# The diagonal of each expert row: built by VectorE in one instruction, one row behind the dot, instead of by two instructions of ScalarE

## The chip, the cores and the metric

One core of a Trainium2 chip runs the whole program in one launch. The metric is device time in microseconds (us), the median of the runs shown. About 0.2% of it (13 us) is the least difference that a measurement of this kernel can tell from none.

## The reference, cut to what matters

Two layers of a trunk. Each ends in a block with product-key experts (PEER) for 640 tokens: per token and per head (8 heads), 16 of 16384 experts are chosen, their rows `u` and `v` (1024 floats each) are gathered, and

```
g = jax.nn.softmax(best, axis=-1)
act = jax.nn.gelu(jnp.einsum('td,thkd->thk', xb, ue), approximate=False)
return jnp.einsum('thk,thkd->td', g * act, ve)
```

So every token needs, for 8 x 16 experts, a dot product with `u`, a gelu, a product with the softmax share, and a weighted sum of the `v` rows. Everything is float32.

## The kernel before, in words

The stage is the function `experts`, called once for each of the two layers. The 640 tokens are 5 blocks of 128 (one token to a partition). A **unit** is one head of one block: 8 x 5 = 40 units in a layer, numbered `n`, with head `h = n // 5` and block `b = n % 5`. A **row** is one of the 16 chosen experts of a unit, numbered `s`: for each of the 128 tokens its own expert. A layer has 640 rows, the program 1280.

What happens to a row, and on which engine:

- **POOL** issues one indirect DMA per row (L1652): 128 pieces of 8 KB, u and v together, 1.05 MB, into one of 8 slots (4 in `ring`, 4 in `early`). Before it reuses a slot it waits for `v_used`, the end of the matmuls of the row 8 before (L1650).
- **VectorE** (DVE) waits for the row's landing and takes the dot of the u half with the token's vector, which stands in PSUM (`ps_h`), into one column of `dot` (L1964). Behind the dot of row s it does part s of choosing the experts of unit n+2 (`choose`, L1661), the shares of unit n+1 at s = 7 (`shares`, L1744), and, in the last three units, pieces of the layer norm that follows (`behind_dot`, L1846). Behind row 15 it adds the sum of the unit before to `y_tok` (`gather_sum`, L1772, L1780).
- **ScalarE** (ACT) takes the gelu of that one column (L2070), multiplies it with the column of `share` into `wgt` (L2074), and multiplies the 128x128 identity with that column into one of 8 diagonals (L2078). In between it copies the next unit's token vectors to PSUM (`rows_of`, L2022, before the gelu of row 15), does the softmax exponentials (`soften`, L2028, at the start of a unit, with a table load before and one behind it), copies queries (L2017) and rounds query weights (L2006).
- **TensorE** (PE) waits for the landing and for `diag_ready`, and adds diagonal times the v half to the unit's sum in PSUM: 2 products of 512 columns, four matmul instructions in the trace (L2127). In its order also stand `ask`, the query projection for the unit three ahead, half of it before row 2 and half before row 5 (L2107, in 22 of the 40 units of a layer), and `score` (L2120) before row 13.

Each engine's order is written out by hand; nothing reorders it. At the head of the stage ScalarE, VectorE and TensorE still prepare the tokens while the first rows are in flight. `shares(0)` stands behind the dot of row 1, after `head_low_of(4)`. ScalarE waits for it in front of the weight of row 0 (L2072). At the tail the last unit's sum is added, gated and normalised for the last block (`gather_sum` to `new_low_of`, L1984 to L1997), one step behind the other.

Of the kernel before, what the change touches and what calls it, by code (L numbers as in the profile page):

```python
# [21 lines left out]
ALU = mybir.AluOpType  # L22
ACT = mybir.ActivationFunctionType
AX = mybir.AxisListType

P = 128
# [15 lines left out]
TOPK = 16  # L42
# [14 lines left out]
def fresh(name):  # L57

    return f"{name}_{next(COUNT)}"
# [1455 lines left out]
def experts(nc, l, T, h_split, h_tok, y_tok, r_tok, norm, early, small, ident, uv_in, ring, middle, x_to, w_next):  # L1515
# [4 lines left out]
    units = NB * PH  # L1520
    with ExitStack() as ctx:
        def sb(name, shape, dt=F32):
            return ctx.enter_context(nc.sbuf_tensor(fresh(name), shape, dt))
# [14 lines left out]
        diag = [carve(1, P) for _ in range(DIAGS)]  # L1538
# [9 lines left out]
        act_v = [sb(f"ex_act{j}", [P, TOPK]) for j in range(2)]  # L1548
        soft = [sb(f"ex_soft{j}", [P, TOPK]) for j in range(2)]
        total = [sb(f"ex_total{j}", [P, 1]) for j in range(2)]  # L1550
        share = [sb(f"ex_share{j}", [P, TOPK]) for j in range(2)]
        wgt = [sb(f"ex_w{j}", [P, TOPK]) for j in range(2)]
        top, top_i = sb("ex_top", [P, 2, TOPK]), sb("ex_topi", [P, 2, TOPK], U32)
        top_f = sb("ex_topf", [P, 2, TOPK])
        best, pos = sb("ex_best", [P, TOPK]), sb("ex_pos", [P, TOPK], U32)
# [17 lines left out]
        def where(n):  # L1573
            return n // NB, n % NB
# [3 lines left out]
            return 3 * h + b // 2  # L1578

        with stage(nc, "ex_in", "ex_wraw", "ex_high", "ex_low", "ex_asked", "ex_turned", "ex_scored", "ex_udone", "ex_vdone", "ex_gelu",  # L1580
                   "ex_wgt", "ex_diagd", "ex_yout", "ex_going", "ex_dve", "ex_routed", "ex_recip", "ex_share", "ex_softd", "ex_centred", "ex_picking", "ex_listed", "ex_rows",
                   "ex_xin", "ex_gatein", "ex_gbin", "ex_vecin", "ex_tail", "ex_var", "ex_root", "ex_xdone", "ex_hdone", "ex_tp", "ex_nhigh",
                   "ex_nlow", "ex_stored", "ex_hroot", "ex_head", "ex_n", "ex_h", "ex_htp", "ex_hhigh", "ex_hlow",
                   "ex_kept", "ex_gfirst") as (block, sems):
            (loaded, raw_in, high_done, low_done, asked, turned, scored, dotted, v_used, gelu_done,
             weighed, diag_ready, y_out, going, dve_steps, routed, recip_done, share_ready, soft_done, centred_done, picking, listed, rows_ready,
             x_in, gate_in, gb_in, vec_in, tail_steps, var_done, root_done, x_done, h_done, transposed, new_high, new_low, stored,
             head_root, head_steps, n_done, n_scaled, h_turned, h_high, h_low, kept, first_gb) = sems
            head_psum = ps_y
# [68 lines left out]
            def _(dve):  # L1658
                V = nc.vector

                def choose(n, part):  # L1661
# [76 lines left out]
                    if part == 15:  # L1738
# [2 lines left out]
                        behind(15)  # L1741
                        V.tensor_scalar(index[n % 4][:], num[:, 0], base[:, bass.ds(l, 1)], None, ALU.add).then_inc(routed, 1)

                def shares(n):  # L1744
                    dve.wait_ge(soft_done, n + 1)
                    if n >= 2:
                        dve.wait_ge(weighed, TOPK * (n - 1))
                    V.reciprocal(total[n % 2][:], total[n % 2][:]).then_inc(recip_done, 1)
                    dve.wait_ge(recip_done, n + 1)
                    V.tensor_scalar(share[n % 2][:], soft[n % 2][:], total[n % 2][:], None, ALU.mult).then_inc(share_ready, 1)  # L1750
# [85 lines left out]
                def modulated_plus(b):  # L1836
                    if goes_on:
                        V.tensor_tensor(h_new[:, b, :], h_new[:, b, :], vec[b // (NB - 1)][:, 0, :], ALU.add).then_inc(h_done, 1)
# [119 lines left out]
                for n in range(units):  # L1958
                    h, b = where(n)
                    dve.wait_ge(rows_ready, n + 1)  # L1960
                    for s in range(TOPK):
                        row = u_row[s % SLOTS]
                        dve.wait_ge(uv_in[s % SLOTS], (l * units + n) * 32 + 16 * (s // SLOTS + 1))
                        V.tensor_tensor_reduce(out=row, in0=row, in1=ps_h[:], scale=1.0, scalar=0.0, op0=ALU.mult,  # L1964
                                               op1=ALU.add, accum_out=dot[n % 2][:, s:s + 1]).then_inc(dotted, 1)
                        if n == 0 and s == 1:
                            head_low_of(4)
                            shares(0)
                        if n + 2 < units:
                            if s == 1:  # L1970
                                choose(n + 2, 0)
                            if s:
                                choose(n + 2, s)
                        if s == 7 and n + 1 < units:
                            shares(n + 1)
                        if n == 0 and s == 9:
                            low(1)
                        if s == 11 and b == NB - 1 and h + 2 < PH:
                            low(h + 2)
                        behind_dot(n, s)  # L1980
                    if 0 < n <= FIRST:
                        gather_sum(n - 1)

                modulated_plus(3)  # L1984
                again_plus(4)
                gather_sum(units - 1)
# [13 lines left out]
            def _(act):  # L2000
# [56 lines left out]
                for n in range(units):  # L2057
                    h, b = where(n)
                    if n + 1 < units:
                        soften(n + 1)  # L2060
                    if n == units - 2:
                        roots(2, 0, 2)
                    if n == units - 1:
                        roots(3, 2, 3)
                    for s in range(TOPK):
                        r, at = TOPK * n + s, slice(s, s + 1)
                        act.wait_ge(dotted, r + 1)
                        if s == TOPK - 1 and n + 1 < units:
                            rows_of(n + 1)
                        act.activation(act_v[n % 2][:, at], dot[n % 2][:, at], ACT.Gelu).then_inc(gelu_done, 1)  # L2070
                        if s == 0:
                            act.wait_ge(share_ready, n + 1)  # L2072
                        act.wait_ge(gelu_done, r + 1)
                        act.activation(wgt[n % 2][:, at], act_v[n % 2][:, at], ACT.Copy, scale=share[n % 2][:, at]).then_inc(weighed, 1)  # L2074
                        act.wait_ge(weighed, r + 1)
                        if r >= DIAGS:
                            act.wait_ge(v_used, r + 1 - DIAGS)
                        act.activation(diag[s % DIAGS], ident[:], ACT.Copy, scale=wgt[n % 2][:, at]).then_inc(diag_ready, 1)  # L2078
                        if s == 9 and n and n + LEAD < units and where(n + LEAD)[1] % 2 == 0:
                            turn(n + LEAD)  # L2080
                        if s == 10 and b == 2 and h + 2 < PH:
                            high(h + 2)
                        if n == units - 2 and s == 8:
                            new_high_of(0)
                        if n == units - 2 and s == 14:
                            new_high_of(1)
                        if n == units - 1 and s == 9:
                            new_high_of(2)
                            roots(4, 3, 4)
# [238 lines left out]
```

## Time and profile before

| | us |
|---|---|
| median of 3 runs | 6549.34 (6547.1 to 6550.38) |
| the profiled execution | 6546.48 |
| its span, first to last instruction | 6544.7 |
| mean granted TensorE clock in it | 0.964 |

Busy share of the span: PE 86%, DVE 61%, ACT 39%, POOL 24%. The expert stages run from about 1600 to 3300 us and from about 4840 us to the end. A view by stretch gives for a stretch the busy time of each engine with its number of instructions, the granted clock of TensorE (1.00 is 2.4 GHz, 0.50 is 1.2 GHz, in between is a mixture of the two levels), the DMA engines' busy share and what they moved. A timeline gives start, duration and instruction, with the idle time before it and what ended that in brackets.

### The profile page before, as it was taken

What the parts mean: (1) busy time and instruction counts of PE and PEld (TensorE: products, weight loads), DVE (VectorE), ACT (ScalarE), POOL (GpSimd) and SP (SyncE); (2) the same over time, 40 slices, a digit from 0 to 9 for tenths busy, and PEclk for the clock granted to TensorE, in tenths of its full rate; (3) what the DMA queues carried; (4) which work ended last, traced back from release to release, by engine and by line L of the source; (5) the groups of instructions that cost most, each with busy time, mean ns of one, the idle gap of its engine ahead of it and who ended that gap; (6) DMA issues with size and microseconds to landing.
All of it is one profiled execution on the core that took longest, in us unless ns stands there. A gap on an engine that the chain in (4) does not pass through costs nothing. (4 is left out here: it accounts for less than half of the span.)

```text
span 6544.7 us, 97658 instructions
## 1 busy us (share of the span) xinstructions
PE 5598.1 (86%) x36912; PEld 3958.8 (60%) x36912; DVE 3986.2 (61%) x8225; ACT 2568.0 (39%) x6060; POOL 1563.4 (24%) x1625
## 2 busy tenths in 40 slices
PE   7988999988888888878788899998978888888886
PEld 6878999778333343433377789997863333343332
DVE  3556244456777776767835562444677777777777
ACT  2654211241444444444426541122424444444444
POOL 0430000001333333333304300000023333333332
PEclk8999999998999999999999999999989999999999
DMA  4011122233999999999930121213149999999998
GB/s 188 5 48 66 65 78 82 101 125 118 410 417 421 416 415 413 413 421 418 415 127 5 48 79 65 78 69 126 60 182 421 421 417 410 419 412 413 413 419 361
DMA packets 240999, 1632.96 MB, mean 250 GB/s; under 512 B 27168, under 2 KB 49120, under 8 KB 64100
## 3 DMA queue, kind: packets, MB, share of 16 engines
q0 software_dynamic: 184320, 1342.26, 49.7%
q1 hardware_dynamic: 56214, 284.46, 11.8%
q8 instruction: 297, 4.87, 0.3%
q14 instruction: 168, 1.38, 0.1%
HBM read 1611.68 MB, written 17.56 MB: 249 GB/s over the span
## 5 line engine op out<-in xcount | busy, mean ns | idle before, releaser
L2127 PE MATMUL ex_ps_y<-ring,peer_small 128*128 128x512 f32 x2560 | 1249.9, 630 | 300.8 <-ACT peer_small L2078 300.1
L2127 PE MATMUL ex_ps_y<-early,peer_small 128*128 128x512 f32 x2560 | 1218.0, 605 | 303.0 <-ACT peer_small L2078 298.8
L2127 PEld LDWEIGHTS ex_ps_y<-ring,peer_small 128*128 128x128 f32 x2560 | 481.5, 199 | 1027.3 <-issue 1025.9
L1964 DVE CUSTOM_DVE_ANT_0 early<-early,ex_ps_h 128x1024 f32<-128x1024 f32 x640 | 781.0, 1220 | 509.4 <-DMA early<-in_peer_uv,ex_index 508.1
L2127 PEld LDWEIGHTS ex_ps_y<-early,peer_small 128*128 128x128 f32 x2560 | 447.8, 189 | 979.9 <-issue 979.2
L1964 DVE CUSTOM_DVE_ANT_0 ring<-ring,ex_ps_h 128x1024 f32<-128x1024 f32 x640 | 780.5, 1220 | 400.1 <-DMA ring<-in_peer_uv,ex_index 391.3
L1652 POOL DMA_INDIRECT ring<-in_peer_uv,ex_index x640 | 625.7, 978 | 1146.4 <-PE ex_ps_y L2127 919.7
L2070 ACT ACTIVATE ex_act<-ex_dot 128x1 f32<-128x1 f32 x1280 | 257.0, 201 | 1592.5 <-DVE ex_dot L1964 1591.6
L1652 POOL DMA_INDIRECT early<-in_peer_uv,ex_index x640 | 606.6, 948 | 1027.6 <-PE ex_ps_y L2127 991.0
L2078 ACT ACTIVATE peer_small<-ident,ex_w 128x128 f32<-128x128 f32 x1280 | 514.1, 402 | 41.8
L2074 ACT ACTIVATE ex_w<-ex_act,ex_share 128x1 f32<-128x1 f32 x1280 | 376.9, 294 | 46.4
L1116 POOL TENSOR_SCALAR ring<-ring 128x2048 f32<-128x2048 f32 x2 | 10.8, 5386 | 1574.4 <-DMA ring<-mod_rows 1574.4
L258 PE MATMUL conv_ps<-h_high,conv_wh 128*128 128x320 f32 x1024 | 316.4, 309 | 9.0 <-DVE conv_wl L156 9.0
L258 PE MATMUL conv_ps<-h_low,conv_wh 128*128 128x320 f32 x1024 | 316.3, 309 | 0.0
L258 PE MATMUL conv_ps<-h_high,conv_wl 128*128 128x320 f32 x1024 | 316.3, 309 | 0.0
L258 PE MATMUL rf_ps<-rf_wh,h_high 128*128 128x256 f32 x960 | 269.2, 280 | 15.2 <-DVE rf_wl L156 15.2
L2107 PE MATMUL ex_ps_q<-h_high,ex_wh 128*128 128x256 f32 (+1 forms) x768 | 251.0, 327 | 29.1 <-DVE h_low L156 29.1
L258 PE MATMUL rf_ps<-rf_wh,h_low 128*128 128x256 f32 x960 | 269.3, 280 | 0.0
L258 PE MATMUL rf_ps<-rf_wl,h_high 128*128 128x256 f32 x960 | 268.8, 280 | 0.0
L2107 PE MATMUL ex_ps_q<-h_low,ex_wh 128*128 128x256 f32 (+1 forms) x768 | 216.4, 282 | 0.0
L2107 PE MATMUL ex_ps_q<-h_high,ex_wl 128*128 128x256 f32 (+1 forms) x768 | 216.1, 281 | 0.0
L156 DVE TENSOR_TENSOR rf_wl<-ring,rf_wh 128x2048 fp32r<-128x2048 f32 (+1 forms) x36 | 74.7, 2085 | 231.7 <-ACT rf_wh L285 231.7
(340 smaller groups left out, 12547.2 us busy)
## 6 DMA issues: line engine op xcount, KB each, us to landing
ring<-in_w_in SPq DMA_DIRECT2D x54, 2048.0 KB, 7.9
ring<-in_mod_w SPq DMA_DIRECT2D x22, 2048.0 KB, 7.9
ring<-in_w_branch SPq DMA_DIRECT2D x12, 2048.0 KB, 8.0
room<-in_peer_wq SPq DMA_DIRECT2D x14, 1024.0 KB, 25.8
ring<-in_peer_uv,ex_index POOLq DMA_INDIRECT x640, 14.0
early<-in_peer_uv,ex_index POOLq DMA_INDIRECT x640, 14.7
ring<-in_w_out SPq DMA_DIRECT2D x4, 2048.0 KB, 8.4
x_rows<-main SPq DMA_DIRECT2D x10, 512.0 KB, 7.0
```

The lines of the kernel that those rows point to most:

```text
L156: return nc.vector.tensor_tensor(low, full, high.bitcast(F32), ALU.subtract)
L258: last = nc.tensor.matmul(ps[:, at:at + cols], lhs, rhs, start=k == 0 and n == 0, stop=k == KT - 1 and n == 2)
L1116: step(P_.tensor_scalar(vec[:, :, 1, :], vec[:, :, 1, :], 1.0, None, ALU.add))
L1652: nc.gpsimd.indirect_dma_start(pair_row[s % SLOTS], None, T["peer_uv"], bass.IndirectOffsetOnAxis(ap=index[n % 4][:, s:s + 1], axis=0)).th ...
L1964: V.tensor_tensor_reduce(out=row, in0=row, in1=ps_h[:], scale=1.0, scalar=0.0, op0=ALU.mult, op1=ALU.add, accum_out=dot[n % 2][:, s:s + 1] ...
L2070: act.activation(act_v[n % 2][:, at], dot[n % 2][:, at], ACT.Gelu).then_inc(gelu_done, 1)
L2074: act.activation(wgt[n % 2][:, at], act_v[n % 2][:, at], ACT.Copy, scale=share[n % 2][:, at]).then_inc(weighed, 1)
L2078: act.activation(diag[s % DIAGS], ident[:], ACT.Copy, scale=wgt[n % 2][:, at]).then_inc(diag_ready, 1)
L2107: last = nc.tensor.matmul(ps_q[:, a, 0:width], w[h % 2][:, k, w_cols], h_split[x][:, k, toks], start=k == 0 and m == 0, stop=k == KT - 1 a ...
L2127: last = nc.tensor.matmul(ps_y[n % 2][:, c:c + 512], diag[s % DIAGS], v_row[s % SLOTS][:, c:c + 512], start=s == 0, stop=s == TOPK - 1)
```

## The change

The product with the share and the scaling of the identity leave ScalarE. VectorE makes the diagonal in one `tensor_scalar` with two per-partition factors: identity x gelu x share. In its order the diagonal of row r stands behind the dot of row r+1 and before the pieces of `choose`, so VectorE waits in front of it for ScalarE's gelu of row r. The last row's diagonal stands behind the loop. `shares(0)` moves from behind the dot of row 1 to behind the dot of row 0. The tile `wgt` and the semaphore `weighed` go.

```diff
+                def diagonal(r):
+                    n, s = divmod(r, TOPK)
+                    at = slice(s, s + 1)
+                    dve.wait_ge(gelu_done, r + 1)
+                    if s == 0:
+                        dve.wait_ge(share_ready, n + 1)
+                    if r >= DIAGS:
+                        dve.wait_ge(v_used, r + 1 - DIAGS)
+                    V.tensor_scalar(diag[s % DIAGS], ident[:], act_v[n % 2][:, at], share[n % 2][:, at], ALU.mult, ALU.mult).then_inc(diag_ready, 1)
...
                 def shares(n):
                     dve.wait_ge(soft_done, n + 1)
                     if n >= 2:
-                        dve.wait_ge(weighed, TOPK * (n - 1))
+                        dve.wait_ge(diag_ready, TOPK * (n - 1))
...
+                        if n == 0 and s == 0:
+                            shares(0)
                         if n == 0 and s == 1:
                             head_low_of(4)
-                            shares(0)
+                        if n or s:
+                            diagonal(TOPK * n + s - 1)
                         if n + 2 < units:
...
+                diagonal(TOPK * units - 1)
                 modulated_plus(3)
...
                         act.activation(act_v[n % 2][:, at], dot[n % 2][:, at], ACT.Gelu).then_inc(gelu_done, 1)
-                        if s == 0:
-                            act.wait_ge(share_ready, n + 1)
-                        act.wait_ge(gelu_done, r + 1)
-                        act.activation(wgt[n % 2][:, at], act_v[n % 2][:, at], ACT.Copy, scale=share[n % 2][:, at]).then_inc(weighed, 1)
-                        act.wait_ge(weighed, r + 1)
-                        if r >= DIAGS:
-                            act.wait_ge(v_used, r + 1 - DIAGS)
-                        act.activation(diag[s % DIAGS], ident[:], ACT.Copy, scale=wgt[n % 2][:, at]).then_inc(diag_ready, 1)
```

## Rows read from the trace of the kernel before

**Rows 1.** By stretch: first two long ones, then five single units with an `ask`
```profile
1680.00:3125.00 1445.00, 1195.71 (x3409) 547.50 (x3409) 1025.64 (x2511) 657.72 (x1896) 534.93 (x563) 0.98 1.01 417
...
4905.00:6355.00 1450.00, 1195.43 (x3414) 546.30 (x3412) 1026.93 (x2509) 657.58 (x1899) 543.96 (x566) 0.99 1.01 416
...
1924.58:1965.25 40.67, 36.37 (x117) 18.50 (x116) 28.74 (x74) 20.37 (x55) 15.43 (x16) 0.96 1.00 406
...
2089.07:2128.84 39.77, 34.74 (x118) 17.62 (x116) 28.72 (x74) 18.37 (x54) 14.99 (x16) 1.00 1.01 420
2128.84:2169.99 41.15, 36.45 (x117) 18.32 (x116) 28.66 (x74) 20.27 (x55) 14.99 (x16) 0.96 1.00 402
...
5737.05:5777.86 40.81, 36.18 (x117) 18.30 (x116) 28.98 (x74) 18.36 (x54) 14.91 (x16) 0.96 0.98 389
...
6191.17:6231.19 40.02, 36.02 (x117) 18.59 (x116) 28.84 (x73) 18.57 (x54) 14.92 (x16) 0.96 1.00 402
```

**Rows 2.** Timeline of PE, 2126 to 2156 us: row 15, rows 0 and 1, rows 5 to 7
```profile
2130.94 1.95 PE L2127 MATMUL ex_ps_y<-early,peer_small 128*128 128x512 f32 x4 [1.53 <-ACT peer_small L2078]
2134.90 5.37 PE L2127 MATMUL ex_ps_y<-ring,peer_small 128*128 128x512 f32 x8 [2.00 <-ACT peer_small L2078]
...
2150.72 5.31 PE L2127 MATMUL ex_ps_y<-early,peer_small 128*128 128x512 f32 x12
```

**Rows 3.** By stretch: the first 4.6 us of that matmul pair (columns as in rows 1)
```profile
2134.90:2139.50 4.60, 4.60 (x7) 2.00 (x8) 3.91 (x14) 2.23 (x8) 0.94 (x1) 0.63 1.01 420
```

**Rows 4.** Timeline of ACT, 2128.8 to 2140 us
```profile
2128.89 1.03 ACT L2022 ACTIVATE ex_ps_h<-room 128x1024 f32<-128x1024 f32 x1 [1.57 <-DVE ex_dot L1964]
2129.85 0.19 ACT L2070 ACTIVATE ex_act<-ex_dot 128x1 f32<-128x1 f32 x1
...
2130.82 1.28 ACT L2028 ACT_TABLE_LOAD   x1
...
2133.73 0.20 ACT L2070 ACTIVATE ex_act<-ex_dot 128x1 f32<-128x1 f32 x1
```

**Rows 5.** Timeline of DVE, 2127 to 2137 us: the dots of rows 15, 0, 1 and 2
```profile
2127.62 1.22 DVE L1964 CUSTOM_DVE_ANT_0 early<-early,ex_ps_h 128x1024 f32<-128x1024 f32 x1 [0.71 <-DMA early<-in_peer_uv,ex_index]
...
2130.25 1.21 DVE L1964 CUSTOM_DVE_ANT_0 ring<-ring,ex_ps_h 128x1024 f32<-128x1024 f32 x1
...
2132.54 1.22 DVE L1964 CUSTOM_DVE_ANT_0 ring<-ring,ex_ps_h 128x1024 f32<-128x1024 f32 x1 [1.07 <-DMA ring<-in_peer_uv,ex_index]
...
2135.03 1.22 DVE L1964 CUSTOM_DVE_ANT_0 ring<-ring,ex_ps_h 128x1024 f32<-128x1024 f32 x1 [0.29 <-DMA ring<-in_peer_uv,ex_index]
```

**Rows 6.** Groups of the page, busy and mean ns: what leaves ScalarE
```profile
L2078 ACT ACTIVATE peer_small<-ident,ex_w 128x128 f32<-128x128 f32 x1280 | 514.1, 402 | 41.8
L2074 ACT ACTIVATE ex_w<-ex_act,ex_share 128x1 f32<-128x1 f32 x1280 | 376.9, 294 | 46.4
```

**Rows 7.** Groups of DVE by form: the scalings nearest to the new instruction
```profile
L873 DVE TENSOR_SCALAR room<-att_ps_o,att_ri 128x128 f32<-128x128 f32 x80 | 27.7, 346 | 7.7 <-PE att_ps_o L811 6.8
...
L1759 DVE TENSOR_SCALAR main<-room,norm_mv,ex_root 128x1024 f32<-128x1024 f32 x10 | 7.9, 807 | 0.1
```

**Rows 8.** Durations of one DVE line: min/median/max ns
```profile
L1750 DVE TENSOR_SCALAR ex_share<-ex_soft,ex_total x80: 233/234/447, 1644.3 to 6461.5; 128x16 f32<-128x16 f32 x80
```

**Rows 9.** Group of the page: POOL's issues into `early`
```profile
L1652 POOL DMA_INDIRECT early<-in_peer_uv,ex_index x640 | 606.6, 948 | 1027.6 <-PE ex_ps_y L2127 991.0
```

**Rows 10.** By stretch: unit 38 of the first layer (columns as in rows 1)
```profile
3204.50:3246.05 41.55, 34.05 (x82) 14.24 (x80) 39.31 (x60) 21.37 (x57) 17.48 (x16) 0.92 0.99 403
```

**Rows 11.** Timeline of PE at the head of the first layer: its first rows
```profile
1646.78 9.35 PE L2127 MATMUL ex_ps_y<-ring,peer_small 128*128 128x512 f32 x16 [7.16 <-ACT peer_small L2078]
```

**Rows 12.** Timeline at the tail of the first layer: DVE's last dot, PE's last two rows
```profile
3294.66 1.95 PE L2127 MATMUL ex_ps_y<-early,peer_small 128*128 128x512 f32 x4 [2.23 <-ACT peer_small L2078]
3295.06 1.22 DVE L1964 CUSTOM_DVE_ANT_0 early<-early,ex_ps_h 128x1024 f32<-128x1024 f32 x1 [0.40 <-DMA early<-in_peer_uv,ex_index]
...
3297.43 1.96 PE L2127 MATMUL ex_ps_y<-early,peer_small 128*128 128x512 f32 x4 [0.82 <-ACT peer_small L2078]
```

More of the change, by code:

```diff
@@ L1551, in experts @@
         share = [sb(f"ex_share{j}", [P, TOPK]) for j in range(2)]
-        wgt = [sb(f"ex_w{j}", [P, TOPK]) for j in range(2)]
         top, top_i = sb("ex_top", [P, 2, TOPK]), sb("ex_topi", [P, 2, TOPK], U32)
@@ L1580, in experts @@
         with stage(nc, "ex_in", "ex_wraw", "ex_high", "ex_low", "ex_asked", "ex_turned", "ex_scored", "ex_udone", "ex_vdone", "ex_gelu",
-                   "ex_wgt", "ex_diagd", "ex_yout", "ex_going", "ex_dve", "ex_routed", "ex_recip", "ex_share", "ex_softd", "ex_centred", "ex_picking", "ex_listed", "ex_rows",
+                   "ex_diagd", "ex_yout", "ex_going", "ex_dve", "ex_routed", "ex_recip", "ex_share", "ex_softd", "ex_centred", "ex_picking", "ex_listed", "ex_rows",
                    "ex_xin", "ex_gatein", "ex_gbin", "ex_vecin", "ex_tail", "ex_var", "ex_root", "ex_xdone", "ex_hdone", "ex_tp", "ex_nhigh",
@@ L1585, in experts @@
             (loaded, raw_in, high_done, low_done, asked, turned, scored, dotted, v_used, gelu_done,
-             weighed, diag_ready, y_out, going, dve_steps, routed, recip_done, share_ready, soft_done, centred_done, picking, listed, rows_ready,
+             diag_ready, y_out, going, dve_steps, routed, recip_done, share_ready, soft_done, centred_done, picking, listed, rows_ready,
              x_in, gate_in, gb_in, vec_in, tail_steps, var_done, root_done, x_done, h_done, transposed, new_high, new_low, stored,
```

## The prediction, written before the changed kernel was run

> **What bounds the kernel now.** I read the views by stretch first. In the steady part of both expert stages (1445 and 1450 us) the DMA engines are busy all the time and move 417 and 416 GB/s, while ScalarE is busy 46% and VectorE 71% [rows 1]. So the stage goes at the rate of the gathers, one row of 1.05 MB in 2.49 us at 421 GB/s. Work that leaves ScalarE gains nothing by itself, and the question is what the change does to the 1% between 417 and 421.
>
> Cut by unit, that 1% has a pattern. Of the 44 units with an `ask` (22 a layer), 24 have a granted clock of 1.00, and all but one of them move 416 GB/s or more, like the unit at 2089 us. The other 20 have 0.96 or less, and 12 of those, the ones at 1924 us to 6191 us, move only 389 to 407 [rows 1]. What a unit loses is (421 - GB/s)/421 of its time: 1.4 us at 406, 1.9 at 402, 3.1 at 389; over the 12 it is 26.4 us. The two long stretches together are short of 421 by 4/421 x 1445 + 5/421 x 1450 = 31 us, so this is most of it.
>
> The timelines of the unit at 2129 us show why. TensorE sits idle 1.53 us before row 15 and 2.00 us before row 0, both times for ScalarE's diagonal [rows 2]. Just behind that the clock falls: 0.63 over the next 4.6 us, a mixture of 1.2 and 2.4 GHz [rows 3]. Rows 0 and 1 then take 5.37 us [rows 2] instead of some 3.7 (an ordinary row takes 1.95 [rows 12], and two in a row overlap a little). The two halves of the `ask` come on top, so rows 5 to 7 start only at 2150.72 [rows 2], slots come free late, and the DMA queue runs short. The idle time comes from ScalarE: behind the dot of row 15 it copies 1.03 us, takes the gelu, loads a table, does the exponentials, loads a table again, and reaches the gelu of row 0 at 2133.73 [rows 4], 2.3 us after that dot has ended (2130.25 + 1.21) [rows 5].
>
> **The change, part by part.**
>
> *ScalarE* loses 1280 x 0.402 + 1280 x 0.294 = 891 us of work [rows 6]. Nothing waits on its busy time, so that is worth 0. Its gelu of row 0 comes 0.7 us earlier, because weight and diagonal of row 15 are gone from in front of the table load: at about 2133.0.
>
> *VectorE* gains 1280 instructions of 128 columns. The trace has no such form. From above: 346 ns, same shape, read from PSUM. From the side: two pointers, 1024 columns, 807 ns [rows 7], and one pointer, 16 columns, 234 ns [rows 8]; the line between those gives 234 + 112 x 0.57 = 298 ns. I take 0.30, ends 0.23 and 0.35. That makes 384 us, 0.30 of each 2.49 us: from 71% to 83% busy. The cover is its idle time in front of a landing, so 0 in the steady part. It has no cover where VectorE is full, in unit 38 of the first layer: 39.31 of 41.55 us busy [rows 10]. Sixteen diagonals are 4.8 us there, the free time is 2.2, and its first diagonal also waits for a gelu behind two more table loads. Some of the lag is borne by the queue, and the clock loss that this unit has today (403 GB/s, 1.8 us) may go. I set +2, ends 0 and +6. In the second layer there is nothing of the next layer's to prepare, and I set 0.
>
> *The order, in an ordinary row.* Before, TensorE starts 1.15 us behind a dot's end (3297.43 less 3295.06 + 1.22) [rows 12]. After, it starts one row later, 2.49 + 0.30 + 0.14 for the handoff = 2.93 us behind its own dot: 1.8 us later. This delays the slot, POOL's reissue and the queue's filling by 1.8 us. Rows in an `ask` unit are released later than that today, and those with clock 1.00 still move 420 [rows 1]. So where no `ask` is near it costs 0.
>
> *The order at the start of a unit.* This decides. In the unit at 2129 us the dots of rows 0, 1, 2 end at 2131.46, 2133.76, 2136.25 [rows 5]. After: the diagonal of row 15 stands behind dot 0, so its matmuls start near 2131.9, not 2130.94. That of row 0 stands behind dot 1 and its gelu is there by 2133.2: matmuls near 2134.2, not 2134.90. That of row 1 stands behind dot 2: near 2136.7. Before, at the full clock, row 1 would start some 1.8 us behind row 0 (half of those 3.7), 2136.7 as well. So TensorE's idle times of 1.53 and 2.00 us become three or four of about 0.6, what an ordinary row has, and the `ask` still starts when it did before. I expect the clock to stay at 1.00 there. Of the 26.4 us I take 90%: **-24**, ends 0 and -31.
>
> *What the `ask` units lose anew.* Row 1's matmul can be late by what the choosing behind dot 1 and 0.30 more push dot 2: it had 0.29 us idle before it [rows 5]. 0.1 us in 44 units is 4 us; I take +3, ends 0 and +13 (0.3 us each).
>
> *The head.* The first matmul waits for the shares [rows 11]. Counted from the end of the exponentials, ScalarE needed a table load of 1.28 [rows 4], 0.20 + 0.29 + 0.40 and a handoff, 2.3 us. Now VectorE needs the dot of row 1 (1.2), the low half of 1024 columns (1.2), 0.30 and the handoff, 2.8 us. +0.5 a layer, **+1**, ends -2 and +3. Moving `shares(0)` forward issues nothing new, but VectorE stands idle ahead of dot 1 instead of behind it.
>
> *The tail.* Today row 638's matmuls end at 3296.61, before row 639's start at 3297.43 [rows 12]. Now 638's start behind dot 639 (3296.28 + 0.44 = 3296.7), and 639's follow 1.8 us later and end near 3300.4 instead of 3299.4. The whole end chain shifts with it: +1 a layer, **+2**, ends 0 and +3.
>
> *Queues.* POOL, SP and the DMAs have nothing added. VectorE's new wait for the gelu stands in front of `choose`, `gather_sum` and the next dot. The gelu is ready by the next dot's end by 0.6 us at row 0 and by more elsewhere. The wait for the diagonal's buffer is for a row 8 back.
>
> Sum: -24 + 2 + 3 + 1 + 2 = -16 us against the profiled execution's 6546.48, so 6530.5. The median of the runs stands 2.9 above that execution, so **6533 us**. About 0.2% (13 us) is what a measurement can tell from no change.
>
> *A rule that speaks against this.* In the trace a one-pointer scaling on VectorE takes 0.234 us and at most 0.447 [rows 8], and POOL's issue takes 0.948 on average [rows 9]. The Trainium skill ("SBUF — State Buffer", section "Who interferes with whom") says that a `tensor_scalar` in a two-port mode and a GpSimd instruction lock each other out, and that a gather issued by GpSimd then looks slow because its descriptors wait. The trace agrees as far as VectorE waits up to 0.2 us; whether POOL would wait for the new instruction no row shows.
>
> **The rivals.**
>
> 1. *TensorE's idle time only moves* (chance 0.20, no change). If the clock falls as often with the idle time before row 15 or behind VectorE's 2 us conversions, the 24 us stay away and +8 remain: 6557. For it: I know the fall only behind gaps near 2 us, not which gaps spare it. Against it: 24 units with `ask` kept 1.00.
> 2. *Row 1's diagonal is late at the `ask`* (0.14, slower). The units at 421 GB/s have no slack left: 1.7 us more on rows 0 and 1 cost the 12 units 2.2 us each. If the matmuls of row 1 start later than today by x over about 0.3 us, 44 units lose x - 0.3 each. It outweighs the gain from x = 0.8. If the full 1.8 us of an ordinary row come through (the gelu of row 0 not ready, or TensorE not idle at the boundary as I read it), it is 44 x 1.5 = 66 plus 8: 6623. At x = 0.8 it is 6555. For it: VectorE has three more 0.30 us in the first 5 us of a unit. Against it: row 1's start comes out equal above.
> 3. *POOL waits for each diagonal* (0.06, no change). If issues were held 0.30 us wherever they meet one, only the `ask` units would notice: 44 x 0.3 = 13 on top of the forecast, 6546. This is the skill's rule taken at its full size.
> 4. *All 31 us come back and head and tail cost nothing* (0.04, faster): 6518.
> 5. *The diagonal is no faster than it looks from above and eats what it gives in the last three units of both layers* (0.04, no change): 6540.
>
> **How the numbers follow.** The forecast has 0.52, rival 4 another 0.04: faster 0.56. Rivals 1, 3 and 5 make 0.30 for the same. Rival 2 makes 0.14 for slower. The range reaches from 6516 (all back, small costs) to 6561 (rival 1 with its costs at the upper end, rival 2 at its start) and leaves out most of rival 2. The likeliest case's own range is 6520 to 6545.
>
> **What would show it.** Right: PE's idle before row 15 and row 0 under 1 us; the granted clock 1.00 in nearly all units with `ask`; 419 GB/s or more over both long stretches; a diagonal of 0.30 us on VectorE; VectorE near 83% there. Wrong: units at 0.96 still there (rival 1); clock 1.00 but `ask` units below 416 GB/s (rival 2); POOL's issue well above 0.95 us (rival 3).

## The result: slower, and the profile after

The changed kernel took 6576.01 us (median of 5 runs, 6559.67 to 6584.88) against 6550.38 (5 runs, 6547.1 to 6559.91) beside it: 1.0036 times the time before, interval 1.0025 to 1.0047. The forecast was 6533. The profiled execution took 6578.64 us, of which the span is 6576.8.

The steady parts of both expert stages, by stretch (busy us and count for PE, PEld, DVE, ACT, POOL, then granted clock, DMA share, GB/s), answer to the two long rows of [rows 1]:

```profile
1680.00:3140.00 1460.00, 1206.72 (x3411) 529.79 (x3410) 1165.17 (x3072) 271.49 (x771) 544.57 (x565) 1.00 1.01 414
4920.00:6375.00 1455.00, 1199.64 (x3401) 528.21 (x3400) 1162.52 (x3068) 267.45 (x765) 546.66 (x563) 1.00 1.01 413
```

Three signs that the prediction named for "right" came true: the clock is 1.00, VectorE is 80% busy, and TensorE's idle time before rows 15 and 0 is 0.92 and 0.14 us (medians of units 3 to 36), where it was 1.48 and 2.00. One did not: the gathers move 414 and 413 GB/s, not 419 or more, where they moved 417 and 416. In 32 of the 44 units with an `ask` they move less than 416, at a clock of 1.00 in 41 of the 44; that is the sign for "wrong" that the prediction gave to rival 2. The costliest groups (line, engine, operation, out<-in, count, busy us, mean ns, idle before and its releaser):

```profile
L1973 DVE CUSTOM_DVE_ANT_0 early<-early,ex_ps_h 128x1024 f32<-128x1024 f32 x640 | 780.9, 1220 | 371.3 <-DMA early<-in_peer_uv,ex_index 369.2
...
L1651 POOL DMA_INDIRECT ring<-in_peer_uv,ex_index x640 | 642.3, 1004 | 1173.6 <-PE ex_ps_y L2132 955.4
L2083 ACT ACTIVATE ex_act<-ex_dot 128x1 f32<-128x1 f32 x1280 | 258.1, 202 | 2526.1 <-DVE ex_dot L1973 2525.1
L1651 POOL DMA_INDIRECT early<-in_peer_uv,ex_index x640 | 616.6, 963 | 1008.1 <-PE ex_ps_y L2132 975.1
L1751 DVE TENSOR_SCALAR peer_small<-ident,ex_act,ex_share 128x128 f32<-128x128 f32 x1280 | 446.9, 349 | 1.7 <-ACT ex_act L2083 1.7
```

The diagonal takes 349 ns, at the upper end of what was given (0.23 to 0.35), and waits 1.7 us in all for the gelu. VectorE still idles for DMA ahead of the dots, so it has not become the bound.

**Where the time went.** From the first gather's issue to the last landing, the two layers took 1667.0 + 1659.6 = 3326.6 us before and 1684.9 + 1673.8 = 3358.7 after: +32.1, as much as the span grew (6544.7 to 6576.8). From the last landing to the last expert matmul came 4.5 and 4.4 us before, 6.6 and 5.3 after. The other stages gave 3 us back. Of the +32.1, 25.6 lie in units 1 to 38 of the two layers, last landing of unit 0 to last landing of unit 38 (3132.1 us before, 3157.7 after), 1.1 in the last units, and 5.5 in the first ones. Those 5.5 need not be the change's: the first units took 98.2 us in this one execution of the kernel before, and 103.9 in that of experiment 9, whose code is the same there.

**What a landing looks like.** A row lands every 2.49 us, which sets the start of its dot. In units 1 to 38 of both layers, 45 landings before and 65 after come 3.2 to 3.7 us behind the one before; these are the "late landings" from here on. The dots of the changed kernel, in VectorE's timeline (start, us, ..., idle time before):

```profile
1969.14 1.22 DVE L1973 CUSTOM_DVE_ANT_0 early<-early,ex_ps_h 128x1024 f32<-128x1024 f32 x1 [0.41 <-DMA early<-in_peer_uv,ex_index]
1972.60 1.22 DVE L1973 CUSTOM_DVE_ANT_0 early<-early,ex_ps_h 128x1024 f32<-128x1024 f32 x1 [1.38 <-DMA early<-in_peer_uv,ex_index]
...
2017.34 1.22 DVE L1973 CUSTOM_DVE_ANT_0 ring<-ring,ex_ps_h 128x1024 f32<-128x1024 f32 x1 [0.60 <-DMA ring<-in_peer_uv,ex_index]
2020.80 1.22 DVE L1973 CUSTOM_DVE_ANT_0 ring<-ring,ex_ps_h 128x1024 f32<-128x1024 f32 x1 [1.00 <-DMA ring<-in_peer_uv,ex_index]
```

Two dots here start 3.46 us behind the last one; between them stand 18 rows on time. The late rows of this stretch are 90, 108, 127, 146, ..., 181, 199, 217, 235, 253, 272, 291: one in 18.3 (201 rows, 11 steps, the missing one counted). In the kernel before they are 198, 226, 249, 276, 299, 326, one in 25.6. The DMA view of 2018 to 2019.5 us, which holds the moment 2 us ahead of the late landing at 2020.8:

```profile
q0 software_dynamic: 86, 0.60, 98.8%
q14 instruction: 1, 0.01, 1.4%
```

A packet of code. It began 2.06 us before that landing, and the late landings of rows 54, 108, 127 and 146 have one 2.05 to 2.07 us before them too. In all, 34 of the 65 late landings have a packet of q14 that began 1.9 to 2.2 us before them, and 4 of the 1118 that come less than 3 us behind the one before. The two pages' DMA queues (packets, MB, share of 16 engines), before and after:

```profile
q8 instruction: 297, 4.87, 0.3%
q14 instruction: 168, 1.38, 0.1%
```

```profile
q8 instruction: 297, 4.87, 0.3%
q14 instruction: 158, 1.29, 0.1%
```

1.38 MB in 168 packets is 8.2 KB each. From 1680 to 3125 and from 4905 to 6350 us the trace holds 5722 records of VectorE before and 7921 after (semaphore instructions with them), over 1126 and 1120 rows: 5.08 and 7.07 a row. If a packet is 128 instructions of an engine's stream, VectorE takes one every 25.2 and every 18.1 rows: the two periods above. ScalarE's records fell from 5113 to 1653, 27 packets less, VectorE's rose by 17; in those stretches q14 has 102 packets before and 91 after. So the traces suggest that VectorE's code, not ScalarE's, comes with the late landings. This was seen only after most of the experiments below; they are told in the order in which they were run.

### The profile page after: what moved, and what is told of

It reads as the page before. It is cut to its first block and busy times, and to the rows that moved or that the text cites. A ratio compares the mean times of both kernels' runs of the same rounds, so it can differ in the third digit from the quotient of the medians.

```text
span 6576.8 us, 96288 instructions
## 1 busy us (share of the span) xinstructions
PE 5621.1 (85%) x36912; PEld 3926.9 (60%) x36912; DVE 4301.4 (65%) x9505; ACT 1686.7 (26%) x3500; POOL 1590.0 (24%) x1625
## 3 DMA queue, kind: packets, MB, share of 16 engines
q8 instruction: 297, 4.87, 0.3%
## 5 line engine op out<-in xcount | busy, mean ns | idle before, releaser
L2132 PEld LDWEIGHTS ex_ps_y<-ring,peer_small 128*128 128x128 f32 x2560 | 442.0, 190 | 1113.1 <-issue 1096.8
L1651 POOL DMA_INDIRECT ring<-in_peer_uv,ex_index x640 | 642.3, 1004 | 1173.6 <-PE ex_ps_y L2132 955.4
L1751 DVE TENSOR_SCALAR peer_small<-ident,ex_act,ex_share 128x128 f32<-128x128 f32 x1280 | 446.9, 349 | 1.7 <-ACT ex_act L2083 1.7
L156 DVE TENSOR_TENSOR conv_wl<-ring,conv_wh 128x2048 fp32r<-128x2048 f32 (+1 forms) x42 | 91.7, 2187 | 202.6 <-ACT conv_wh L285 202.6
```

The source lines that it names most:

```text
L156: return nc.vector.tensor_tensor(low, full, high.bitcast(F32), ALU.subtract)
L1651: nc.gpsimd.indirect_dma_start(pair_row[s % SLOTS], None, T["peer_uv"], bass.IndirectOffsetOnAxis(ap=index[n % 4][:, s:s + 1], axis=0)).th ...
L1751: V.tensor_scalar(diag[s % DIAGS], ident[:], act_v[n % 2][:, at], share[n % 2][:, at], ALU.mult, ALU.mult).then_inc(diag_ready, 1)
L2132: last = nc.tensor.matmul(ps_y[n % 2][:, c:c + 512], diag[s % DIAGS], v_row[s % SLOTS][:, c:c + 512], start=s == 0, stop=s == TOPK - 1)
```

## The experiments

The kernel before ran beside each batch (medians 6550.4 to 6552.0 us). "Landing time" is first issue to last landing, both layers added, in the one profiled execution: before 3326.6, changed kernel 3358.7. One execution says little to within some 5 us: experiments 3, 9 and 10, whose times agree with that of before, have 3327.6, 3331.7 and 3322.1.

**1. The slot's late release alone.** POOL reuses a slot one row later, with everything else as before.

```diff
-                        if TOPK * n + s >= SLOTS:
-                            pool.wait_ge(v_used, TOPK * n + s + 1 - SLOTS)
+                        if TOPK * n + s >= SLOTS - 1:
+                            pool.wait_ge(v_used, TOPK * n + s + 2 - SLOTS)
```

> The kernel before; POOL reuses a slot only when the row 7 before (not 8) has ended, so each gather is issued one row (about 2.5 us) later and the DMA queue is that much shorter. Nothing else changes. Theory Q (the changed kernel loses because every row frees its slot 1.8 us later, and the queue of gathers is too short to bear it): slower than before by 20 us or more, with both long stretches at 414 GB/s or less. Theory V (it loses because of VectorE's added instructions, which push dots and hold POOL's issues): within 10 us of before, as I assumed in the prediction.

Measured: 6557.16 us, 1.0013 (1.0004 to 1.0022), landing time 3337.1, 43 late landings. A release 2.49 us later costs about 8 us (3 to 14 by the interval). The queue theory in that size fell.

**2. VectorE's work alone.** Kernel before, with a scaled identity that nobody reads behind each dot.

```diff
+                        r = TOPK * n + s
+                        if s == 0 and n:
+                            dve.wait_ge(share_ready, n + 1)
+                        if 1 < r < TOPK * units - 1:
+                            if r + 1 >= DIAGS:
+                                dve.wait_ge(v_used, r + 2 - DIAGS)
+                            V.tensor_scalar(diag[(s + 1) % DIAGS], ident[:], share[n % 2][:, s:s + 1], share[n % 2][:, s:s + 1], ALU.mult, ALU.mult)
```

> The kernel before, plus the changed kernel's scaling of the identity on VectorE behind each dot, written into the next diagonal's tile, which ScalarE overwrites; nothing waits for it. Theory V: slower by 15 us or more, POOL's issues above 960 ns on average. Theory Q: within 8 us of before; VectorE's share rises to about 83% in the steady part, the GB/s stay at 416 to 417.

Measured: 6558.77 us, 1.0015 (1.0006 to 1.0024), landing time 3343.0, 56 late landings, 178 packets on q14. A part of the loss, but not all.

**3. The row of delay alone.** ScalarE keeps its three steps, but makes weight and diagonal of row r - 1 behind the gelu of row r.

```diff
                         act.activation(act_v..., dot..., ACT.Gelu).then_inc(gelu_done, 1)
...
+                        if r:
+                            diagonal(r - 1)
...
+                diagonal(TOPK * units - 1)
```

> The kernel before; ScalarE makes weight and diagonal of row r behind the gelu of row r+1, VectorE is as before. Each row frees its slot about 2.5 us later than before, 0.7 us later than in the changed kernel. Theory Q: slower than before by 25 us or more (as much as the changed kernel or somewhat more). Theory V: within 10 us of before.

Measured: 6547.61 us, 0.9995 (0.9986 to 1.0004), landing time 3327.6, 46 late landings. The long stretches:

```profile
1680.00:3125.00 1445.00, 1179.32 (x3404) 534.71 (x3404) 1024.94 (x2511) 598.01 (x1898) 536.05 (x564) 1.00 1.01 417
4905.00:6350.00 1445.00, 1179.74 (x3406) 534.51 (x3404) 1025.27 (x2508) 594.02 (x1893) 538.89 (x565) 1.00 1.01 417
```

This is the prediction's own test. The diagonal comes later than in the changed kernel, the clock is 1.00 in both stretches, and the rate is the 417 of before. So neither the fallen clock nor the delay cost anything that can be seen. A small cost of each that cancels the other isn't excluded: units 1 to 38 are 3.8 us shorter (3128.3 against 3132.1), far from the 24 of the forecast.

**4. The diagonal behind its own row.** Changed kernel, diagonal(r) behind dot r and its choosing.

```diff
-                        if n or s:
-                            diagonal(TOPK * n + s - 1)
                         if n + 2 < units:
...
+                        diagonal(TOPK * n + s)
...
-                diagonal(TOPK * units - 1)
```

> The changed kernel with the diagonal of row r on VectorE behind the dot of row r and its part of choosing, instead of behind the next dot. The same instructions; slots come free at about the time of before. Theory Q: the 26 us come back, 6550 us or less, and if the clock stays at 1.00 at the starts of units perhaps 6535. Theory V: stays at 6570 or more, and the wait for the gelu in front of the next dot adds to it.

Measured: 6582.51 us, 1.0053 (1.004 to 1.0067), landing time 3353.8, 62 late landings. A gather is issued 14.9 us ahead of its landing (median), as before (14.7; changed kernel 13.0), so the release is early again, and units 1 to 38 take as long as in the changed kernel (3157.8 us). The late release was not the cause. In the first layer 16.3 us pass from the last landing to the last expert matmul (changed kernel 6.6), which is where this kernel loses more.

**5. Another form of the diagonal**, meant not to hold up POOL (rival 3).

```diff
-V.tensor_scalar(diag[s % DIAGS], ident[:], act_v[n % 2][:, at], share[n % 2][:, at], ALU.mult, ALU.mult)
+V.scalar_tensor_tensor(diag[s % DIAGS], ident[:], act_v[n % 2][:, at], share[n % 2][:, at].to_broadcast([P, P]), ALU.mult, ALU.mult)
```

> The changed kernel (6576, 1.0036), with VectorE's diagonal in another form: scalar_tensor_tensor, identity times gelu (a pointer) times the share broadcast over 128 columns. Same place, same waits. Theory P, POOL is locked out while VectorE's tensor_scalar runs (its issues over 1 us summed to 60 us of excess, before 34), and the gathers of the units with queries come late: this form can't take both ports for itself, so POOL's issues fall back to 0.98 us mean and the time to 6560 or less (ratio 1.001 or less). Theory C, VectorE simply is late (its own busy time, whatever the form): no gain, 6572 to 6595, more if the form is slower than 349 ns.

Measured: 6574.99 us, 1.0046 (1.0033 to 1.006), landing time 3358.3, 62 late landings. The new form takes 0.348 us. POOL's issues stayed at 0.980 us on average (0.984 in the changed kernel). Neither the time nor POOL moved.

**6. Experiments 2 and 3 together** (both edits).

> The kernel before with both earlier edits at once: ScalarE makes weight and diagonal one row behind (alone 0.9995), and VectorE makes an unused scaled identity behind each dot (alone 1.0015). So VectorE has the changed kernel's work and TensorE the changed kernel's delay, but TensorE waits on ScalarE and VectorE waits for no gelu. Theory A, the costs add: 6549 + 8 = 6555 to 6561 (1.001 to 1.002), and what the changed kernel has on top (some 17 us) comes from the hand from VectorE to TensorE. Theory M, late rows and a busier VectorE multiply (the second matters only where slots are released late): 6570 to 6582, as the changed kernel.

Measured: 6554.81 us, 1.0007 (0.9998 to 1.0016), landing time 3335.5, 56 late landings. The costs do not multiply: units 1 to 38 take 14.9 us more than in experiment 3, as experiment 2 takes 14.8 more than the kernel before. This kernel has VectorE's data work and more than the delay of the changed one, and is 21 us faster. What differs is the stream: 10356 instructions on VectorE against 11548, 9004 before (counted in the built programs).

**7. The first shares back in their old place.**

```diff
-                        if n == 0 and s == 0:
-                            shares(0)
                         if n == 0 and s == 1:
                             head_low_of(4)
+                            shares(0)
```

> The changed kernel with the first shares where the kernel before makes them (behind dot 1, head_low_of(4)), the first diagonal right behind them. Theory H, the changed head costs 3 us a layer because VectorE stands idle for the exponentials ahead of dot 1 and everything behind starts late: 6570 (1.0027). Theory N, head cost is small and only moves: 6574 to 6579, as the changed kernel.

Measured: 6572.94 us, 1.0038 (1.0024 to 1.0051), landing time 3355.4, 59 late landings. The head is not it.

**8 to 10. The long step moved**, in the changed kernel, in the one before and in that of experiment 3.

```diff
-                        if s == 11 and b == NB - 1 and h + 2 < PH:
+                        if s == 0 and b == NB - 2 and h + 2 < PH:
                             low(h + 2)
```

> The changed kernel (6576, 1.0036) with one step moved: low(h + 2), VectorE's 2.1 us subtraction of two SBUF tiles, stands behind dot 0 of the fourth unit of each round of five (b = 3, no queries in it) instead of behind dot 11 of the fifth (b = 4, which has them). Theory L: behind the low part both the diagonal (it is VectorE's now) and POOL's issue (2.66 us where it meets the low part, 1.93 before the change) are late in a unit that has little in flight; it goes, the b = 4 units lose 12 us less of 24 in the two layers, and the time falls by 8 to 20 us: 6556 to 6568 (1.0009 to 1.0027). Theory O, the place of the long step is indifferent, the loss of the units with queries comes from the row's order alone: 6573 to 6580.

> The kernel before (6551) with the same step moved. Theory L: ScalarE makes the diagonals there, so only POOL's lateness behind the low part is saved: 6540 to 6549 (0.9985 to 0.9997). Theory O: 6549 to 6553.

> The kernel before with ScalarE one row behind (alone 0.9995, no fallen clock) and the low part moved. Theory L: the two gains add, 6536 to 6546 (0.998 to 0.9993). Theory O: 6545 to 6550.

Measured: 6576.77 us, 1.0037 (1.0024 to 1.0051); 6548.54 us, 1.0001 (0.9992 to 1.001); 6547.88 us, 0.9991 (0.9982 to 1.0001). The theory fell where it mattered, in the changed kernel. The place of the long step is indifferent within what can be measured.

Only then did I line up the late landings: 45, 43, 46, 45, 50 of them in the kernels with 9004 instructions on VectorE (before, 1, 3, 9, 10), 56 and 56 with 10356 (2, 6), 59 to 65 with 11548 (changed, 4, 5, 7, 8).

**11 and 12. Idle instructions on VectorE, then on ScalarE.** Kernel before; the waits are repeated, so they touch no data and bring no new dependence.

```diff
+                        for _ in range(4):
+                            dve.wait_ge(uv_in[s % SLOTS], (l * units + n) * 32 + 16 * (s // SLOTS + 1))
                         dve.wait_ge(uv_in[s % SLOTS], (l * units + n) * 32 + 16 * (s // SLOTS + 1))
```

```diff
-                        act.wait_ge(dotted, r + 1)
+                        for _ in range(5):
+                            act.wait_ge(dotted, r + 1)
```

> The kernel before (6551) with 4 more waits for the gather ahead of each dot on VectorE, all satisfied when the real one is: two more instructions a row in VectorE's stream (2560 in all), that touch no data, and no new dependence. Theory F (fetches): each 8 KB packet of VectorE's code, 128 instructions, holds up one row's landing by 0.95 us in the stretches where the DMA engines are full. Before, 45 landings there take 3.2 to 3.7 us instead of 2.49 and VectorE's records there are 5722, 44.7 times 128. So 18 more such landings (60 to 66), 20 more packets on the instruction queue q14 (168 to 188), and 6564 to 6572 (1.002 to 1.0032). Theory C, only VectorE's own time or the data-dependent waits matter: 6550 to 6555, late landings still 45.

> The kernel before with the same number of idle instructions (2 a row) in ScalarE's stream. ScalarE's code packets go over the same queue by name, but so far the late landings followed VectorE's count alone (45, 45, 54, 62 fetches: 45, 46, 56, 65 late landings) and not ScalarE's (40 fetches before, 13 after the change). Theory F: q14 has 188 packets as above, but 43 to 48 late landings and 6549 to 6555. Theory F2, every engine's code counts alike: 60 to 66 late landings and 6564 to 6572.

Measured on VectorE: 6581.08 us, 1.0052 (1.0038 to 1.0065), landing time 3355.0, 66 late landings. No data work was added, and the whole loss of the change is there:

```profile
1680.00:3125.00 1445.00, 1182.04 (x3379) 538.86 (x3378) 1014.74 (x2490) 651.39 (x1879) 530.65 (x559) 0.99 1.01 413
4920.00:6370.00 1450.00, 1197.72 (x3397) 547.94 (x3395) 1018.24 (x2494) 653.26 (x1885) 538.64 (x563) 0.98 1.01 413
```

Measured on ScalarE: 6558.1 us, 1.0009 (1.0 to 1.0018), landing time 3331.3. Both pages have the same line:

```profile
q14 instruction: 188, 1.54, 0.1%
```

The same 20 packets more cost 30 us in one stream and 7 in the other, and those 7 are less than can be told from nothing. Units 1 to 38 show it best: 3157.9 us with the waits on VectorE, 3132.4 with them on ScalarE, 3132.1 before. Not all fits: ScalarE's kernel has 58 late landings, not 43 to 48, and its time is 3 us above the range of theory F, though 6 below that of F2. Of the 58, about 20 have no code packet within 5 us before them (12 or 13 on VectorE's kernel, 6 before). Its 13 late landings more took no time in units 1 to 38, so a late landing is a sign and not by itself a cost. And VectorE's kernel is 9 us over the expectation; its waits also made the dots start 0.4 us later behind their landings on average, which may be the rest. So the next ones only take instructions away.

**13. The changed kernel without the wait for the diagonal's buffer.** The gather that dot r waited for was issued behind the same count of that semaphore.

```diff
-                    if r >= DIAGS:
-                        dve.wait_ge(v_used, r + 1 - DIAGS)
```

> The changed kernel (6576, 1.0036) without VectorE's wait for the diagonal's buffer (the gather that the dot before waited for was issued behind the same count). VectorE's stream is 1186 instructions shorter, the data work and its order are the same. Theory F: 9 fetches less (8 in the long stretches), late landings 65 to about 56, 6566 to 6571 (1.0022 to 1.003). Theory C: 6574 to 6578.

Measured: 6564.79 us, 1.002 (1.0011 to 1.0029), landing time 3342.4, 55 late landings, 149 packets. 1186 instructions less, the same data work in the same order, 11 us less; the dots start as far behind their landings as in the changed kernel (0.26 us on average, there 0.27).

**14. A kernel meant to beat both:** experiment 10's, without the increments `dve.sem_inc(picking, 1)` in the choosing.

> A kernel meant to beat both: before, with ScalarE one row behind and the low part in the fourth unit (together 0.9991), and without the 640 increments of a counter that nobody waits for in VectorE's choosing. Theory F: 5 fetches less, late landings 50 to about 45, 4 to 5 us less than the 6548 of the kernel without the last edit: 6541 to 6546 (0.998 to 0.999). Theory C: 6546 to 6550.

Measured: 6535.19 us, 0.9976 (0.9965 to 0.9986), landing time 3321.9, 40 late landings, 164 packets. That is 6 us below the range of theory F (6541). The profiled execution is the slowest of the eight (6546.6), and its units 1 to 38 are 4.9 us shorter than in experiment 10.

**15 and 16. The same increments taken from experiment 13's kernel and from the one before.**

```diff
-                        dve.sem_inc(picking, 1)
```

> The changed kernel without the wait for the diagonal's buffer (that alone: 1.0020) and without the 640 increments of the counter that nobody waits for. VectorE does the change's whole data work, in 9722 instructions (changed kernel 11548, before 9004). Theory F, its code is what costs, 1.3 to 1.7 us for each 128 instructions in the long stretches: 4.4 packets less than the kernel with one edit, 6556 to 6561 (1.0008 to 1.0015), records of VectorE in the long stretches near 6340 and 3332 to 3338 us from first issue to last landing in the two layers together. Theory C: 6563 to 6566.

> The kernel before without the 640 increments alone. Theory F: 4.4 packets less in the long stretches, 6543 to 6546 (0.9988 to 0.9993) and 3318 to 3322 us from first issue to last landing (before 3326.6). Theory C: the increments take 0.03 us of an idle engine, 6549 to 6552.

Measured: 6555.24 us, 1.0006 (0.9997 to 1.0015), landing time 3335.4, 47 late landings; and 6538.42 us, 0.9982 (0.9973 to 0.9991), landing time 3327.0, 42 late landings. The changed kernel's whole data work stands at the time of before, once its stream is short. Without the increments, the kernel before is 12 us faster (0.9982 by the ratio) than with them, more than expected. But the landing time of its profiled execution is that of before and not the expected 3318 to 3322, units 1 to 38 are only 2.5 us shorter, and the 13 us that its span is shorter lie in the other stages, which the edit doesn't touch. So this last step (and part of experiment 14's gain) isn't shown to be fetched code.

All kernels, in the order of VectorE's instructions. "Units 1 to 38" is the time from the last landing of unit 0 to that of unit 38, both layers added:

| kernel | VectorE's instructions | q14 packets | late landings | units 1 to 38, us | landing time, us | ratio |
|---|---|---|---|---|---|---|
| before without increments (16) | 8364 | 163 | 42 | 3129.6 | 3327.0 | 0.9982 |
| 14 | 8364 | 164 | 40 | 3124.4 | 3321.9 | 0.9976 |
| before | 9004 | 168 | 45 | 3132.1 | 3326.6 | 1 |
| 1 | 9004 | 168 | 43 | 3136.5 | 3337.1 | 1.0013 |
| 3 | 9004 | 168 | 46 | 3128.3 | 3327.6 | 0.9995 |
| 9 | 9004 | 169 | 45 | 3131.6 | 3331.7 | 1.0001 |
| 10 | 9004 | 168 | 50 | 3129.3 | 3322.1 | 0.9991 |
| before, ScalarE idle waits (12) | 9004 | 188 | 58 | 3132.4 | 3331.3 | 1.0009 |
| 15 | 9722 | 144 | 47 | 3135.6 | 3335.4 | 1.0006 |
| 2 | 10356 | 178 | 56 | 3146.9 | 3343.0 | 1.0015 |
| 6 | 10356 | 178 | 56 | 3143.2 | 3335.5 | 1.0007 |
| 13 | 10362 | 149 | 55 | 3144.5 | 3342.4 | 1.0020 |
| changed | 11548 | 158 | 65 | 3157.7 | 3358.7 | 1.0036 |
| 4 | 11548 | 158 | 62 | 3157.8 | 3353.8 | 1.0053 |
| 5 | 11548 | 158 | 62 | 3158.0 | 3358.3 | 1.0046 |
| 7 | 11548 | 158 | 59 | 3157.3 | 3355.4 | 1.0038 |
| 8 | 11548 | 158 | 59 | 3154.8 | 3354.4 | 1.0037 |
| before, VectorE idle waits (11) | 11564 | 188 | 66 | 3157.9 | 3355.0 | 1.0052 |

Units 1 to 38 follow VectorE's count: a straight line through the 18 kernels gives 1.26 us for 128 instructions, and they stand 2.2 us from it (root mean square). The packets of q14 alone don't order them.

## Why the prediction was wrong

**The step that failed is the last: "POOL, SP and the DMAs have nothing added."** The change adds two instructions a row to VectorE's stream, the scaling and a wait that needs an instruction of its own; they are 2544 instructions, 20 packets of code, that come through the same DMA engines, in a stage that goes at the rate of these engines. In units 1 to 38, which hold 19 of the 20 packets, they go with 25.6 us, or 1.3 us a packet. Experiments 11, 13 and 15 move the time with the count, up and down, with the data work unchanged; 14 and 16 go the same way, by more than the code accounts for. What was taken from ScalarE gave nothing back that can be seen, since its packets cost nothing there (experiment 12: +0.3 us).

**"The order at the start of a unit", the term of -24,** was wrong in its cause. TensorE's long idle times and the fallen clock went as forecast, but they had cost next to nothing: experiment 3 takes away the fallen clock and the idle time before row 0 (that before row 15 is 1.80 us there), and keeps 417 GB/s. The forecast read a unit's GB/s, and there the clock does show: units with an `ask` in which it falls are short of 421 by 1.3 us each, the others by 0.2. But a row has landed only with the last of the 16 increments that its semaphore gets, while GB/s is what all DMA engines move. A least-squares fit to the lengths of units 1 to 36 of both layers of the kernel before, with a base for each of the five kinds of unit, gives 1.5 us for a late landing and 0.05 for a fallen clock; with the units cut at the landings of their last rows it is 0.3, with an error of 0.3. (Such a fit is weak evidence. On the changed kernel, where nearly every unit has a late landing, it gives nothing for one.) In experiment 3, without any fall, the shortfall is spread over all units with an `ask` (0.7 us each) and its sum is the same, 39 us for units 1 to 38 of both layers. That the other engines idle somewhere while the last one catches up would explain it; this is argued, not shown.

**The other steps.** The taking away of ScalarE's work was worth 0, as said. The diagonal took 0.349 us instead of 0.30 and has its cover. The later release costs nothing that shows at TensorE (experiment 3); for a whole row at POOL it costs about 8 us (experiment 1). The head was given +1 and is too small to see (experiment 7). Units 37 to 39 of the first layer, where VectorE is full, were given +2 and took +2.6 (136.2 to 138.8 us). The tail was given +2 and took +3.0 (2.1 + 0.9). What the `ask` units lose anew, +3, no run separates. So the small terms that can be seen were near; the big one, -24, was about 0, and some 25 us of code were missing.

**The rivals.** None names this. The direction is that of rival 2 ("slower"), its sign too, clock 1.00 with the rate below 416 in `ask` units, but its mechanism is not shown: with the diagonal later still at the `ask`, experiment 3 loses nothing. Rival 3, the rule of the Trainium skill ("SBUF — State Buffer", section "Who interferes with whom"): POOL's issue did grow, from 0.978 to 1.004 us in one of its two groups and from 0.948 to 0.963 in the other. But the 294 issues that overlap a diagonal take 0.959 us on average and the other 986 take 0.991, so POOL does not wait for the diagonal. Experiment 5 changes the form and the time stays. It is the weaker evidence, since the new form has two inputs in SBUF, and the same section says that such an instruction contends with a GpSimd instruction that reads SBUF. Experiment 8 moves the longest step with two inputs, and the time stays. And in experiment 11 the loss comes without any data instruction more that could hold POOL.

## What to carry to other kernels

Where a stage goes at the rate of the DMA engines, an instruction that touches no data still costs: its code comes over the same engines, so look at the instruction queues of the page and at the count of the stream, waits and increments included, before work is moved from one engine to another. An engine with idle time is not free if its code is fetched where the stage is bound; here 2544 instructions more in VectorE's stream go with 26 us, and 891 us of work less on ScalarE gave nothing that can be seen. When a pattern (a fallen clock) marks most but not all of the bad units, test it with one kernel that has the one without the other, and look for a period in the rows.

## What the runs showed of the hardware that was not expected

- Code packets on q14 are 8.2 KB, on q8 16.4 KB (4.87 MB in 297). The counts fit 128 instructions to a q14 packet: +2560 instructions gave +20 packets twice, -640 gave -4 or -5. The Trainium skill ("Runtime: NRT & Kernel Launch", section "Instruction fetch mechanics") has blocks of 16 KB, 256 instructions, and calls the cost mostly hidden. For q14 the trace shows half that size, and with full DMA engines the cost is not hidden: 1.3 us a packet of VectorE's in units 1 to 38.
- VectorE's packets cost, ScalarE's do not: 20 more took 25.8 us in units 1 to 38 in the one stream and 0.3 in the other. That all of one engine's code comes through one DMA engine, and VectorE's through the one that has most to do, would explain it; the trace doesn't say which DMA engine served a packet, so this stays open. (The 16 increments that a landing gives its semaphore are spread over 4.9 us before and 6.0 us after, medians, which would fit an engine that is further behind.) It also stays open why 1.3 us go for 0.95 us of lateness.
- POOL's issue of a gather takes 0.94 us as a rule. The 14 that meet VectorE's subtraction of two SBUF tiles (128x2048, 2.1 to 2.3 us) in the changed kernel take 2.05 to 2.70 us, but for one. Moving that subtraction changed no time (experiment 8), so the delay has its cover in the rows in flight.
- The granted clock is 0.96 or less in 20 of the 44 units with an `ask` of the kernel before and 1.00 in all of experiment 3's, at the same rate and, within 0.1%, in the same time.
